# Moving VectorE's weight splits behind the following head step in the second mixer

## What was changed

VectorE no longer issues `split_lo` at the event that closes the item. It notes the item in a list. Before the first head step it takes it from the list at once, as before; from the first head step on it takes one noted item behind each head step. ScalarE's `split_hi` stays where it was, and so do the waits of all other engines.

```diff
                     split_lo(dve, first + LEAD, (first + LEAD) % SLOTS, 0, starts[names[LEAD]][2])
+                    to_split, weaving = [], False
                     for event in order:
                         kind, _, n = event
...
                         if event in closing and closing[event] < final:
-                            r = closing[event] + SLOTS
+                            to_split.append(closing[event] + SLOTS)
+                        if to_split and not weaving:
+                            r = to_split.pop(0)
                             split_lo(dve, r, r % SLOTS, 0, item_of(r)[3])
...
                             head(n)
+                            weaving = True
+                            if to_split:
+                                r = to_split.pop(0)
+                                split_lo(dve, r, r % SLOTS, 0, item_of(r)[3])
```

## The computation

```python
def shared_kv(h, kv_norm, kv_w, fg_b):
    proj = rmsnorm(h, kv_norm) @ kv_w
    k, v = ...                                   # 16 heads of 64
    zf = proj[..., 2 * D_MODEL:] + fg_b
    c = jnp.cumsum(jax.nn.log_sigmoid(zf), axis=1).transpose(0, 2, 1)
    return k, v, c

def fox_mixer(x, w_q, w_out, k, v, c):
    q = (x @ w_q).reshape(Bsz, T, B_HEADS, B_HDIM).transpose(0, 2, 1, 3)
    ...
    logits = jnp.einsum("bhqd,bhkd->bhqk", q[:, :, s:e], k[:, :, :e]) * scale
    logits = logits + (c[:, :, s:e, None] - c[:, :, None, :e])
    p = jax.nn.softmax(jnp.where(mask, logits, -1e30), axis=-1)
    outs.append(jnp.einsum("bhqk,bhkd->bhqd", p, v[:, :, :e]))
    ...
    return o @ w_out
```

## The kernel as it stood

| | |
|---|---|
| median of 3 runs | 1590.25 us |
| profiled execution | 1589.5 us span |
| TensorE busy | 1464.9 us (92%) |
| VectorE busy | 1043.3 us (66%) |
| ScalarE busy | 780.4 us (49%) |
| GpSimd busy | 282.3 us (18%) |
| HBM | 166 GB/s over the span |

### Profiler output for the unedited kernel

How to read it: one execution, slowest core, us unless ns; L and a number is a source line. 1 busy time by engine, 2 the same in 40 slices (tenths; PEclk the granted TensorE clock), 3 DMA queues, 4 the chain that set the end, 5 groups by cost and what they waited for, 6 DMA issues and landing times. The chain is left out here.

```text
span 1589.5 us, 29025 instructions
## 1 busy us (share of the span) xinstructions
PE 1464.9 (92%) x11301; PEld 1401.3 (88%) x11301; DVE 1043.3 (66%) x1727; ACT 780.4 (49%) x1272; POOL 282.3 (18%) x384
## 2 busy tenths in 40 slices
PE   5999879999787998999997899989999988999997
PEld 4999779999686767899996799989999987899997
DVE  5664677886765444788867754357787666687643
ACT  5655645454354444455445564664443555554341
POOL 0000102120054420111100153202333100123110
PEclk9999999999898988999997999999999999999999
DMA  7433525659432112455781321135776634365451
GB/s 283 182 114 110 203 101 215 221 188 344 169 143 96 54 54 106 151 220 205 294 316 72 138 76 54 54 106 205 272 261 228 225 119 156 106 260 217 143 182 46
DMA packets 41140, 265.80 MB, mean 167 GB/s; under 512 B 4560, under 2 KB 5712, under 8 KB 15440
## 3 DMA queue, kind: packets, MB, share of 16 engines
q1 hardware_dynamic: 41040, 264.44, 45.9%
HBM read 263.38 MB, written 1.05 MB: 166 GB/s over the span
## 5 line engine op out<-in xcount | busy, mean ns | idle before, releaser
L224 DVE TENSOR_TENSOR w_lo<-raw,w_hi 128x2048 fp32r<-128x2048 f32 (+2 forms) x207 | 426.4, 2065 | 235.9 <-ACT w_hi L220 232.0
L220 ACT ACTIVATE w_hi<-raw 128x2048 fp32r<-128x2048 f32 (+3 forms) x224 | 385.8, 1727 | 37.2 <-PE bank L414 33.1
L412 PE MATMUL bank<-x_hi_up,w_hi 128*128 128x272 f32 (+1 forms) x704 | 203.8, 290 | 8.1 <-DVE x_lo_up L717 8.1
L414 PE MATMUL bank<-x_hi_up,w_lo 128*128 128x272 f32 (+1 forms) x704 | 202.1, 287 | 0.0
L413 PE MATMUL bank<-x_lo_up,w_hi 128*128 128x272 f32 (+1 forms) x704 | 201.6, 286 | 0.0
L412 PE MATMUL bank<-z_hi,w_hi 128*128 128x258 f32 x704 | 200.3, 285 | 0.0
L413 PE MATMUL bank<-z_lo,w_hi 128*128 128x258 f32 x704 | 198.7, 282 | 0.0
L414 PE MATMUL bank<-z_hi,w_lo 128*128 128x258 f32 x704 | 198.0, 281 | 0.0
L412 PEld LDWEIGHTS bank<-x_hi_up,w_hi 128*128 128x128 f32 x704 | 133.7, 190 | 9.8 <-issue 8.8
L413 PEld LDWEIGHTS bank<-x_lo_up,w_hi 128*128 128x128 f32 x704 | 134.2, 191 | 0.0
L414 PEld LDWEIGHTS bank<-x_hi_up,w_lo 128*128 128x128 f32 x704 | 133.8, 190 | 0.0
(11 more groups left out here) (461 smaller groups left out, 3898.6 us busy)
## 6 DMA issues: line engine op xcount, KB each, us to landing
raw<-w_up SPq DMA_DIRECT2D x44, 1024.0 KB, 4.8
raw<-w_gu SPq DMA_DIRECT2D x44, 1024.0 KB, 4.8
work<-w_ada SPq DMA_DIRECT2D x27, 1024.0 KB, 5.0
raw<-w_down SPq DMA_DIRECT2D x32, 704.0 KB, 5.0
raw<-w_dn SPq DMA_DIRECT2D x32, 704.0 KB, 4.2
raw<-w_a_in SPq DMA_DIRECT2D x16, 1024.0 KB, 5.5
mod_w_down<-w_ada SPq DMA_DIRECT2D x16, 1024.0 KB, 6.3
raw<-w_gdn_qkv SPq DMA_DIRECT2D x12, 1024.0 KB, 4.8
```

The costliest lines, as they stand in the source:

```text
L220: act.activation(w_hi[:, s, 0:blocks * P], raw[:, s, 0:blocks * P], ACT.Copy).then_inc(hi_split.sem, 1)
L224: dve.tensor_tensor(w_lo[:, s, 0:blocks * P], raw[:, s, 0:blocks * P], w_hi[:, s, 0:blocks * P].bitcast(F32), ALU.subtract).then_inc(lo_sp ...
L412: pe.matmul(o, w_hi[:, s, b], x_hi[:, xk, cols[0]:cols[1]], start=begin, stop=False)
L414: last = pe.matmul(o, w_lo[:, s, b], x_hi[:, xk, cols[0]:cols[1]], start=False, stop=end)
```

## Timing with the edit

About level: a run takes 0.45% less time than it did.

The changed kernel took 1581.0 us (median of 9 runs, 1577.33 to 1583.45) against 1588.53 us of the kernel before (median of 9, 1583.23 to 1592.5). The ratio is 0.9955, 95% interval 0.9942 to 0.9968: 7 us faster, 0.45%. The profiled execution of the changed kernel has a span of 1576.1 us; single executions of either kernel spread over 6 to 9 us, so the two profiled spans are 13.4 us apart and overstate the difference.

The account below looks back on a forecast made before the run. The prediction took TensorE to set the pace between 499 and 576 us. It summed 8.0 us of stops and 2.3 us of clock to about 10.3 us (0.65%), forecasting 1580 us, with 1574 to 1587 us 8 times in 10.

Parts of the forecast that it names:

- All six stops go: Between 499 and 576 us, TensorE's six stops for ScalarE's copy of turned probabilities were to vanish, returning 8.0 us.
- VectorE's 2.29 us cause them: VectorE's 2.29 us low split before masks and maxima delays ScalarE's copy; exponentials were to start up to 3.9 us earlier.
- the wait for the high part: VectorE's wait for ScalarE's high part, ahead of masks and maxima, was also to leave the chain behind TensorE's stops.
- The new place costs nothing: Behind the head step the split lies where VectorE would wait for the next scores; no new wait was counted.
- What is saved stays saved, plus 2.3 us of clock: Savings at 499 to 576 us were to last; most of 2.7 us from granted clocks 0.64 and 0.68 was added.
- the premise of the prediction: Past the stage from 499 to 576 us TensorE is busy nearly throughout, so what is saved should stay saved.
- the clock term: Granted clock of 0.64 and 0.68, 4 us each, would return 2.7 us at 1.0; 2.3 us was counted.
- the case to which it gave 0.29: For the whole kernel, a time within 0.5% of the kernel before, at a chance of 0.29.

## Review

### Why the prediction was nearly right, and which term was not

The main cause of the gain is shown. VectorE did a weight split of 2.29 us ahead of the masks and maxima of the next attention head, six times in the second mixer. ScalarE's exponentials and its copy of turned probabilities came later by that much, and TensorE, which sets the pace, stopped six times for the copy, 8.0 us in all. With the splits behind the head step the stops are 0.2 us.

**All six stops go: right.** 8.0 us became 0.2 us, in two profiles of the changed kernel, against 8.0 us in two profiles of the kernel before.

**VectorE's 2.29 us cause them: right.** With the split left in its old place but cut from 2048 to 128 columns (0.29 us) the stops were 0.2 us and the time 0.9949 of before, although VectorE still waited 3.54 us for the high part. With the split done twice in the old place the stops grew to 16.1 us and the time by 26.4 us, to 1613.02 us. From one turning to the next TensorE then took 2.3 and 2.4 us more than before, which is the added work. The prediction named both the 2.29 us and the wait for the high part; only the first was needed. The Trainium skill, page "VectorE: DVE Perf Modes", section on the perf-mode tier table, gives 2293 ns for a float32 `tensor_tensor` of 2048 elements per partition; the 2.29 us of the trace agree.

**The new place costs nothing: right.** The kernel that cut the split short in the old place does 2.0 us less of VectorE work each time and took 1579.6 us, no clear gain on the changed kernel's 1581.0 and 1577.25 us. VectorE idled 1.5 to 1.6 us in the new place even with the split in. With the split done twice there the kernel took 1577.89 us (0.9931 of before) and the stops were 1.2 us; that doubling is more than the idle time and cost some 2 to 3 us at an equal clock.

**What is saved stays saved, plus 2.3 us of clock: this step failed, in its size.** The prediction saw the granted clock at 0.64 and 0.68 behind two stops and counted 2.3 us as returned for the whole program, since TensorE would be busy nearly throughout past this stage. In the mixer that happened, and more: the falls near 516 and 576 us stand in both profiles of the kernel before and in neither of the changed kernel. The mean clock of the mixer rose from 0.94 and 0.96 to 1.00 and 0.99. But the whole program did not gain it. The table splits the four profiled spans at the first and last turning of probabilities:

| us | ahead of | mixer | behind | span |
|---|---|---|---|---|
| before | 495.7 | 97.4 | 996.4 | 1589.5 |
| before, again | 494.9 | 95.5 | 991.9 | 1582.3 |
| changed | 495.9 | 84.4 | 995.8 | 1576.1 |
| changed, again | 498.6 | 85.2 | 997.7 | 1581.5 |

On the mean the mixer is 11.7 us shorter: 7.8 us of stops (9.1 us of waits for the copy became 1.3 us), and 3.9 us by which TensorE was busy for less time with the same matmuls, which is the clock. The stretch behind it is 2.6 us longer, and the stretch ahead of it, which the change can't touch, 2.0 us longer; 11.7 - 2.6 - 2.0 = 7.1 us, the difference of the mean spans. TensorE idled the same in these stretches in all four profiles, within 0.4 us; what differs is how long it was busy with the same number of matmuls, and that is the clock. Behind the mixer, the kernel before twice, then the changed kernel twice (span, then PE busy):

```profile
593.10:1589.50 996.40, 937.49 (x7441) 906.96 (x7439) 657.51 (x995) 481.36 (x697) 180.19 (x213) 0.97 0.47 168
590.40:1582.30 991.90, 932.89 (x7441) 902.42 (x7439) 657.05 (x995) 481.11 (x697) 182.06 (x213) 0.98 0.47 169
580.30:1576.10 995.80, 936.51 (x7441) 906.02 (x7438) 657.62 (x995) 481.05 (x697) 180.41 (x213) 0.97 0.47 168
583.80:1581.50 997.70, 938.61 (x7441) 907.57 (x7439) 657.37 (x995) 481.30 (x697) 180.53 (x213) 0.97 0.46 168
```

TensorE is idle for 59 us in each of them, so the premise of the prediction does not hold: past this stage there are pauses, and the clock is not granted in full.

In the median runs the changed kernel was 7.5 and 9.3 us faster in two comparisons (ratios 0.9955 and 0.9945). The interval of the first reaches from 5.1 to 9.2 us and excludes 10.3; that of the second, 5.9 to 11.6 us, does not. On the mean of all runs whose clock is on record, 44 of the kernel before and 15 of the changed kernel, the difference is 7.7 us (1587.3 and 1579.7 us), about what the stops alone give.

But the clock has not dropped out of this sum. The 15 runs had a lower mean clock than the 44 (0.9665 against 0.9699), where the forecast needed a higher one. At an equal clock the kernels lie further apart: five runs of each at 0.970 took 1587.2 and 1576.6 us in the mean, three of each at 0.964 took 1592.1 and 1581.4 us. So the change is worth 10.6 to 10.7 us at an equal clock; 7.8 us of it are stops, and no run separates the rest. The changed kernel gave back about 3 us of it, an estimate: 0.0034 of clock, at the 4.9 us by which the kernel before differs between 0.964 and 0.970, is 2.8 us.

Why the clock outside the mixer was lower stays open. In four profiles it can be chance: the 2.0 us ahead of the mixer show that chance alone reaches that size, and the time behind it ranged from 991.9 to 997.7 us over all seven profiles other than that of the doubled split in the old place. Over 15 and 44 runs chance is a poor account: the means of the changed kernel's two sets of runs are 0.9659 and 0.9675, those of the three sets of the kernel before 0.9695 to 0.9703. Yet it doesn't follow from the missing stops alone either: with the split done twice behind the head step they were nearly gone too, and the clock was 0.971 to 0.975. The Trainium skill, page "TensorE: Matmul & The Clock Gate", section "Part 1: The HAM clock gate", says that TensorE runs at half rate when it has been idle and at full rate when it has been busy. The trace agrees in the mixer as far as the two falls go: the clock fell to 0.64 behind 4 us with TensorE busy for 2.08, and did not fall there once it was busy for all 4. At the mixer's end the same pause had no fixed outcome: behind 1.1 us of idle time at 576 to 580 us the clock stayed at 1.00 in one profile of the changed kernel, and in the other, behind 0.9 us of idle time and 0.2 us more, it fell to 0.50. What one stage gets back need not reach the end.

**The time and the chances.** 1580 us was forecast and 1581.0 us measured, but 1.7 us of the closeness come from the base, whose median went from 1590.25 us (3 runs) to 1588.53 us (9 runs). The difference forecast was 10.3 us and the one measured 7.5 us. The prediction said that the verdict at 0.5% hangs on the clock term, and gave 0.68 to a gain of over 0.5%. The gain measured was 0.45%, the case to which it gave 0.29. So the time fits better than the sum behind it.

### What to carry to other kernels

Bulk work that nobody needs soon, such as a weight split four items ahead, belongs behind the short operations that feed the engine setting the pace, not ahead of them: here the same instruction caused 8.0 us of stops in one place and 0.2 us in the other, though VectorE was busy for only 42 of 77 us of the stage. Size such a move by the stops of that engine in the stage, and don't count a fall of the clock behind them as gained for the whole program: here the mixer's clock rose and the program's mean clock did not. When two kernels are compared, look at runs with the same mean clock too; within one kernel it moved the time by 8 us, as much as the change did. Stops that follow each other are not independent: with three of the six put back they came to 3.0 us, not to the 5.7 us that these three had been. Nor do stops alone tell what a delay costs: with the split doubled in the old place they grew by 8.1 us, and the distances between the turnings by 14.2 us.

### What was not expected of the hardware

- Growing stops can cost more than themselves. Doubling six splits added 14.2 us of VectorE work ahead of TensorE's turnings and cost 26.4 us of time: the mixer's mean granted clock went from 0.94 to 0.86, that of the program from 0.971 to 0.956. Taking away 7.8 us of stops gave only 7.5 to 9.3 us.
- Executions of one unchanged kernel differ in the places of the clock's falls: in one profile of the changed kernel the clock fell to 0.50 at the end of the mixer, in the other it stayed at 1.00. The mean clock of the program, of the kernel before, went from 0.964 to 0.973 and the time from 1591.5 to 1583.4 us. A pair of profiled spans (13.4 us apart here) can nearly double the difference of the medians.
